# Last down projection with the activations as the stationary operand, the sample's products in four column groups, and the last norm along the rows of tokens

### Which function is being tuned?

```python
def layer_norm(x, g, b):
    mu = x.mean(-1, keepdims=True)
    var = jnp.square(x - mu).mean(-1, keepdims=True)
    return (x - mu) * lax.rsqrt(var + 1e-5) * g + b

def swiglu(x, wg, wu, wd):          # wg, wu: 1024 x 2816; wd: 2816 x 1024
    return (jax.nn.silu(x @ wg) * (x @ wu)) @ wd

x = layer_norm(alpha * x + swiglu(x, wg, wu, wd), g, b)     # every layer; 32-bit floats
```

### What was edited?

The last down projection takes the activations as the stationary operand and the weights, split into high and low parts, as the moving one, 512 columns at a time: for each of the 22 blocks of the hidden features three products on either half of the 1,024 outputs (`down_own`). The weights lie in the stream by hidden block, 8 tiles to each. The 8 sample tokens are padded to 32 and multiplied by the unsplit f32 weights, four products of 256 columns to each block, in four groups of 32 columns of the array (`down_sample`); they are taken ahead of the own tokens' products, since the low part is written over the unsplit weights. VectorE turns the residual to rows of tokens, the last norm runs along the rows with `bn_stats`, and gains and shifts come as a table of rows (1.4 MB). The diff, cut to its core:

```diff
@@ -85,7 +93,7 @@
 RING = 3
 BATCH = 3
 GROUPS = ([("ug", 8)] * 8 + [("q", 8)] * 4 + [("out0", 8)] * 8 + [("gu0", 8)] * (2 * NF) + [("dn0", NF)] * 8 + [("pd", 8)] * 4
-          + [("cb", 8)] * 12 + [("mix", 1)] * 4 + [("out1", 8)] * 8 + [("gu1", 8)] * (2 * NF) + [("dn1", NF)] * 8)
+          + [("cb", 8)] * 12 + [("mix", 1)] * 4 + [("out1", 8)] * 8 + [("gu1", 8)] * (2 * NF) + [("dn1", KT)] * NF)
 HTL = PT_ // 2
 WV_PARTS = ((0, 2), (2, 4), (4, 6), (6, KT))
 NUG = 8
@@ -126,7 +134,8 @@
 NATIVE = (False, True)
 SPLIT = [[FIRST[g] // HTL + n for n in range(NFOLD, 3 * NF * KT // HTL) if not NATIVE[i]] for i, g in enumerate((G_GU0, G_GU1))]
-SPLIT_NO = {hf: n for n, hf in enumerate(SPLIT[0] + SPLIT[1])}
+DOWN = [FIRST[G_DN1] // HTL + f for f in range(NF)]
+SPLIT_NO = {hf: n for n, hf in enumerate(SPLIT[0] + SPLIT[1] + DOWN)}
 HRING = 6
...
@@ -315,6 +324,17 @@
         Z, o = at("Z", z_at, [P, KT, N0])
         SQ, o = at("SQ", o, [P, KT, N0])
         assert o <= 229344
+        YM, o = at("YM", z_at, [P, D])
+        H8, o = at("H8", o, [P, NF, QUAD])
+        Y8, o = at("Y8", o, [P, 2 * P])
+        BN, o = at("BN", o, [P, 2, 6])
+        BN8, o = at("BN8", o, [P, 6])
+        MV, o = at("MV", o, [P, 2])
+        MV8, o = at("MV8", o, [P, 2])
+        RS, o = at("RS", o, [P, 2])
+        SD, o = at("SD", o, [P, 2])
+        S8, o = at("S8", o, [P, 8])
+        assert o <= z_at + 2 * KT * N0 * 4
         XA, o = at("XA", shared, [P, KT, N0])
         XB, o = at("XB", o, [P, KT, N0])
         PEXT, o = at("PEXT", o, [P, HT, PE_])
@@ -330,8 +350,10 @@
...
@@ -512,6 +534,20 @@
             return KT * sum(not native for native in NATIVE[:l // 2])
+        Y_MADE = len(DVE_TILES) * (len(DIRECT) - 1)
+        Y8_STEPS = 4
+        SHARED = D - 2 * P
+        HALF_IN, ALL_IN = G_DN1 + NF - 1, G_DN1 + NF
+        TURNS = 2 * HT * HT
+        KEPT = kept_before(3) + TURNS
+        B_SAMPLE, B_OWN, B_STAT = 4, (5, bank(G_DN1)), bank(G_DN1 + 1)
+        HIGH_EARLY = {NF - 4: (0, 1), NF - 3: (2,), NF - 2: (3, 4), NF - 1: (5,)}
+        LOW_EARLY = {NF - 3: (0,), NF - 2: (1, 2), NF - 1: (3,)}
+        SAMPLE_EARLY = {NF - 4: (0, 1), NF - 3: (2, 3), NF - 1: (4, 5, 6, 7)}
+
+        def final(name):
+            return FINAL[:, FIN[name]]
+
...
@@ -599,20 +635,26 @@
             for s in range(SLOTS_EARLY):
                 sp.dma_start(LFT[:, key_place(s):key_place(s) + P], SUMF[s * NH:(s + 1) * NH, :]).then_inc(lft_in, 16)
             sp.wait_ge(*chunk_used(NCK - 1))
+            cuts = (0, FIN["gain8"].start // 2, FIN["gain8"].start, F_ALL)
             for p in range(FIRST[G_OUT0] // PT_, NPAIR):
                 ring(p)
+                n = p - FIRST[G_OUT1] // PT_ - 2 * RING
+                if n in (0, 1, 2):
+                    sp.dma_start(FINAL[:, cuts[n]:cuts[n + 1]], t["final"][:, cuts[n]:cuts[n + 1]]).then_inc(final_in, 16)
             sp.wait_ge(w_in[slot(NPAIR - 1)], 16 * loads(NPAIR - 1))
             sp.wait_ge(pext_ready, NFOLD)
-            sp.wait_ge(phist_in, 16)
+            sp.wait_ge(late_hist_in, 32)
             sp.dma_start(t["pool"], PEXT[:, :, OWN:PE_]).then_inc(stored, 16)
             sp.wait_ge(y_ready, 2 * HT)
-            sp.wait_ge(yhist_in, 16)
             sp.dma_start(t["sconv"], YEXT[:, :, OWN:YE]).then_inc(stored, 16)
-            for lo, hi in ((0, HT), (HT, KT)):
-                for o in range(lo, hi):
-                    sp.wait_ge(*x_made(len(BEHIND), o))
-                sp.dma_start(t["y"][:, lo:hi, :], XB[:, lo:hi, 0:N1]).then_inc(y_stored, 16)
-            sp.wait_ge(y_stored, 16 * 2)
+            sp.wait_ge(pool_cen, Y8_STEPS)
+            sp.dma_start(t["y8"], Y8[:]).then_inc(y_stored, 16)
+            for j in range(2):
+                sp.wait_ge(x_ready[1], Y_MADE + j + 1)
+                if j:
+                    sp.wait_ge(pool_cen, Y8_STEPS + 1)
+                sp.dma_start(t["y"][:, HALVES * j:HALVES * (j + 1)], YM[:, HALVES * j:HALVES * (j + 1)]).then_inc(y_stored, 16)
+            sp.wait_ge(y_stored, 16 * 3)
             sp.wait_ge(stored, 16 * 2)
         @block.gpsimd
...
@@ -751,7 +793,19 @@
             if 2 not in DIRECT:
                 centre(2)
-            sums(3)
+            gp.wait_ge(x_ready[0], len(ACT_TILES) * (len(DIRECT) - 1))
+            gp.wait_ge(x_ready[1], len(DVE_TILES) * (len(DIRECT) - 1))
+            gp.memset(H8[:], 0.0).then_inc(pads_zero, 1)
+
+            gp.wait_ge(final_in, 16 * 3)
+            gp.wait_ge(rs_ready, len(BEHIND) + 1)
+            gp.tensor_scalar(Y8[:], Y8[:], S8[:, 0:1], RS[:, 1:2], ALU.subtract, ALU.mult).then_inc(pool_cen, 1)
+            gp.wait_ge(pool_cen, Y8_STEPS - 2)
+            gp.tensor_tensor(Y8[:], Y8[:], final("gain8"), ALU.mult).then_inc(pool_cen, 1)
+            gp.wait_ge(pool_cen, Y8_STEPS - 1)
+            gp.tensor_tensor(Y8[:], Y8[:], final("shift8"), ALU.add).then_inc(pool_cen, 1)
+            gp.wait_ge(x_ready[0], len(ACT_TILES) * (len(DIRECT) - 1) + 1)
+            gp.tensor_tensor(YM[:, SHARED:], YM[:, SHARED:], FINAL[:, FIN["shift"].start + SHARED:FIN["shift"].stop], ALU.add).then_inc(pool_cen, 1)
         @block.tensor
...
@@ -1156,12 +1206,54 @@
                 for i in range(NFOLD):
                     product(BEHIND[l] + i, lambda k: GZ[:, k, 0:n + 2], n + 2, gained if i == 0 else None)
+            def down_sample(f):
+
+                hf = DOWN[f]
+                pe.wait_ge(w_in[slot(hf // 2)], 16 * loads(hf // 2))
+                pe.wait_ge(h_ready, NF + f + 1)
+                raw = raw_half(place, hf).rearrange("p a b -> p (a b)")
+                for q in range(HT):
+                    m = pe.matmul(PS[QUAD * q:QUAD * (q + 1), B_SAMPLE, 0:2 * P], H8[:, f, :], raw[:, 2 * P * q:2 * P * (q + 1)], start=f == 0, stop=f == NF - 1)
+                m.then_inc(sample_made, 1)
+
+            def down_own():
+
+                def half_product(f, j):
+
+                    high = WHI[:, SPLIT_NO[DOWN[f]] % HRING].rearrange("p a b -> p (a b)")
+                    low = raw_half(low_place, DOWN[f]).rearrange("p a b -> p (a b)")
+                    out, cols = PS[:, B_OWN[j], :], slice(HALVES * j, HALVES * (j + 1))
+                    pe.matmul(out, H3[:, f, 0, :], high[:, cols], start=f == 0, stop=False)
+                    pe.matmul(out, H3[:, f, 1, :], high[:, cols], start=False, stop=False)
+                    return pe.matmul(out, H3[:, f, 0, :], low[:, cols], start=False, stop=f == NF - 1)
+
+                pe.wait_ge(taken, G_DN1 - NACC + 2)
+                for f in range(NF):
+                    pe.wait_ge(*low_made(SPLIT_NO[DOWN[f]]))
+                    pe.wait_ge(h_ready, NF + f + 1)
+                    if f < NF - 2:
+                        half_product(f, 0)
+                        half_product(f, 1).then_inc(acc_done, 1)
+                    if f % HT == 0:
+                        for m in range(f + 8, min(f + 8 + HT, NF)):
+                            down_sample(m)
+                    if f == NF - 2:
+                        pe.wait_ge(var_step, len(BEHIND) + 1)
+                        pe.wait_ge(final_in, 16 * 3)
+                        pe.matmul(PS[:, B_STAT, 0:2], final("mean"), MV8[:], start=True, stop=True).then_inc(stat_done, 1)
+                for j in range(2):
+                    half_product(NF - 2, j)
+                    half_product(NF - 1, j).then_inc(acc_done, 1)
+
             def ffn(i, g, n):
                 if NATIVE[i]:
                     product(g + NFOLD, lambda k: XA[:, k, 0:n], n, lambda k: pe.wait_ge(*x_made(2 * i, k)), 2)
                     for m in range(NFOLD + 2, 2 * NF):
                         product(g + m, lambda k: XA[:, k, 0:n], n)
-                    summed(2 * i + 1, lambda k: HN[:, k, 0:n], lambda k: pe.wait_ge(h_ready, NF * i + k + 1))
+                        if m % 2:
+                            for f in SAMPLE_EARLY.get(m // 2, ()):
+                                down_sample(f)
+                    down_own()
                     return
                 split_product(g + NFOLD, X2, n, lambda k: pe.wait_ge(x2_ready, kept_before(2 * i) + k + 1), 2)
                 for m in range(NFOLD + 2, 2 * NF):
...
@@ -1383,20 +1475,34 @@
                     act.wait_ge(h_full, NF * i + f + 1)
                     act.copy(H2[:, f, 0:n], HID[:, f % 2, 0:n]).then_inc(h_hi, 1)
+                def hidden_high(f):
+                    if f == 0:
+                        act.wait_ge(pads_zero, 5)
+                    act.wait_ge(h_full, NF * i + f + 1)
+                    act.copy(H8[:, f, QUAD - NQ:], HID[:, f % 2, OWN:n])
+                    act.copy(H3[:, f, 0, :], HID[:, f % 2, 0:OWN]).then_inc(h_hi, 1)
+
                 def copy_low(p):
                     act.wait_ge(acc_done, p + 1)
                     act.copy(LOWS[:, p % NACC, 0:n], PS[:, bank(p), n:2 * n]).then_inc(low_out, 1)
                 if NATIVE[i]:
                     for f in range(NF):
-                        if NF * i + f >= 2:
```

(144 more changed lines are left out.)

5 lines of the change are left out of this document (removed).

### What did one profiled run look like?

One profiled execution on the slowest core, in us unless ns is written; L12 is line 12 of the kernel. 1 busy time (PEld: TensorE's weight loads), 2 busy tenths in 40 slices (PEclk: granted clock), 3 DMA queues, 4 the chain that ended last, 5 costly groups with the idle time before them and its releaser, 6 DMA issues.

```text
span 506.4 us, 10584 instructions; the slowest of 8 cores (504.2 to 506.4 us)
## 1 busy us (share of the span) xinstructions
PE 491.8 (97%) x4337; PEld 477.1 (94%) x4337; DVE 273.3 (54%) x576; ACT 199.5 (39%) x450; POOL 110.1 (22%) x168
## 2 busy tenths in 40 slices
PE   6999999999999999999999999999999999999992
PEld 5999999999867899999999999999999999999992
DVE  0177988647757738999888565495343000000004
ACT  0345431254457754888787555310232000010002
POOL 2009988867010064000000012100220000000120
PEclk9999999999999999999999999999999999999997
DMA  8999230123071766788887767999897988885921
GB/s 223 316 318 254 71 126 2 49 61 87 1 256 32 241 217 215 252 270 276 257 265 252 247 217 218 295 301 307 283 293 258 302 282 297 281 272 193 308 64 44
DMA packets 19904, 107.64 MB, mean 213 GB/s; under 512 B 3924, under 2 KB 5844, under 8 KB 8336
## 3 DMA queue, kind: packets, MB, share of 16 engines
q1 hardware_dynamic: 18560, 104.03, 64.1%
q0 software_dynamic: 1296, 2.94, 2.1%
HBM read 105.49 MB, written 1.43 MB: 211 GB/s over the span
## 4 chain that ended last, share of the span: by engine, by line
PE 94%; DVE 3%; DMA 1%; ACT 1%; issue 0%; SPq 0%; ACTq 0%; DVEq 0%
PE PS L768 38%; PE PS L795 17%; PE PS L796 7%; PE PS L819 6%; PE PS L820 6%; PE PS L821 6%; PE PS L807 3%; PE PS L1056 2%; PE PS L1043 1%; DMA RINGW<-in_w_start 1%; PE PS L812 1%; PE PS L779 1%; PE PS L847 1%; PE PS L1025 1%; DVE Z L1776 1%; PE PS L1127 0%
## 5 line engine op out<-in xcount | busy, mean ns | idle before, releaser
L1445 DVE TENSOR_TENSOR RINGL<-RINGW,WHI 128x1024 fp32r<-128x1024 f32 x61 | 73.7, 1222 | 16.1 <-ACT WHI L1342 16.1
L795 PE MATMUL PS<-X,WHI 128*128 128x302 f32 x320 | 80.6, 342 | 0.1
L796 PE MATMUL PS<-X,RINGL 128*128 128x152 f32 x320 | 74.9, 234 | 0.0
L768 PE MATMUL PS<-XA,RINGW 128*128 128x136 f32 x640 | 74.4, 278 | 0.0
L768 PEld LDWEIGHTS PS<-XA,RINGW 128*128 128x128 f32 x640 | 74.3, 189 | 0.0
L1342 ACT CAST WHI<-RINGW 128x1024 fp32r<-128x1024 f32 x62 | 63.9, 1045 | 0.0
L796 PEld LDWEIGHTS PS<-X,RINGL 128*128 128x128 f32 x320 | 61.2, 191 | 0.0
L795 PEld LDWEIGHTS PS<-X,WHI 128*128 128x128 f32 x320 | 60.3, 189 | 0.3 <-DVE X L1759 0.2
L731 POOL TENSOR_TENSOR SUMS<-Z 128x151 f32<-128x151 f32 (+1 forms) x4 | 2.0, 497 | 220.4 <-DVE Z L1705 126.3
L795 PE MATMUL PS<-H,WHI 128*128 128x302 f32 x176 | 44.3, 342 | 0.0
L1806 DVE TENSOR_TENSOR HN<-PS,SL 128x136 f32<-128x136 f32 x20 | 6.0, 300 | 65.4 <-PE PS L768 64.7
(11 more groups left out here) (318 smaller groups left out, 997.0 us busy)
## 6 DMA issues: line engine op xcount, KB each, us to landing
RINGW<-in_w_stream SPq DMA_DIRECT2D x83, 1024.0 KB, 5.5
RINGQ<-in_w_stream SPq DMA_DIRECT2D x3, 1024.0 KB, 16.3
RINGW<-in_w_start SPq DMA_DIRECT2D x5, 512.0 KB, 9.7
WVRAW<-in_w_v SPq DMA_DIRECT2D x4, 520.0 KB, 17.4
WKRAW<-in_w_k SPq DMA_DIRECT2D x2, 1024.0 KB, 23.6
XCBRAW<-in_x_keys SPq DMA_DIRECT2D x1, 1536.0 KB, 28.9
XCCRAW<-in_x_keys SPq DMA_DIRECT2D x1, 1536.0 KB, 7.1
CST<-in_consts SPq DMA_DIRECT2D x1, 950.0 KB, 27.8
```

The costliest lines, as they stand in the source:

```text
L768: m = pe.matmul(PS[:, bank(g), 0:n], weight(i), x(k), start=k == 0, stop=k == GROUPS[g][1] - 1)
L795: pe.matmul(PS[:, bank(g), 0:2 * n], WHI[:, no % HRING, i % HTL, :], x[:, k, 0:2 * n], start=k == 0, stop=False)
L796: m = pe.matmul(PS[:, bank(g), 0:n + n % 2], low_place(i // PT_)[:, i % PT_, :], x[:, k, 0:n + n % 2], start=False, stop=k == last)
L1445: return dve.tensor_tensor(out, raw, hi.bitcast(F32), ALU.subtract)
```

### How long did it take before?

| what | value |
|---|---|
| time, median of 3 runs | 509.14 us (508.81 to 509.37) |
| time of the profiled execution | 508.18 us |
| span of its slowest core | 506.4 us (all cores 504.2 to 506.4) |
| TensorE busy | 491.8 us, 97% of the span |
| VectorE busy | 273.3 us, 54% |
| ScalarE busy | 199.5 us, 39% |
| GpSimd busy | 110.1 us, 22% |
| moved by DMA | 107.64 MB, 213 GB/s in the mean |
| share of the chain of waits | TensorE 94%, VectorE 3%, DMA 1%, ScalarE 1% |

### Faster or slower?

Slower: a run takes 5.0% more time than it did.

| | before | after |
|---|---|---|
| time | 509.25 us (508.81 to 509.55, 4 runs) | 535.21 us (532.57 to 536.34, 4 runs) |
| span of the slowest core in the profiled execution | 506.4 us | 532.7 us (core 1; the others 520.4 to 531.2) |
| TensorE busy | 491.8 us, 97% | 503.8 us, 95% |
| VectorE, ScalarE busy | 273.3, 199.5 us | 313.9, 225.1 us |

The ratio is 1.0503, with an interval of 1.0462 to 1.0545: the change costs 26.0 us. The cores, within 2.2 us of each other before, now lie 12.3 us apart.

The account below looks back on a forecast made before the run. TensorE was taken to set the time in the last feed-forward stage. Products -1.0, stops for reloads +15.2 and tail -2.7 summed to +11.5 us, so 520.6; it predicted 520.5 us, 80% range 511.5 to 526.

Parts of the forecast that it names:

- Stops of 15.2 us: Last down projection: TensorE waits about 4.1, 4.5, 4.5 us after f = 0, 4, 8, and some 2.1 for weight 21.
- The 5.2 to 5.6 us put down for a load: Weight ring, last down projection: time from a load's issue to landing, up to 8.8 us in company.
- The step that failed: Sum for the whole change: products -1.0, stops +15.2, tail -2.7, giving +11.5 us.
- Products 1 us less: Last down projection: 132 own products 29.9 us plus 22 sample sets 9.9 us, together 39.8 against 40.9.
- Tail 2.7 us less: Last product to second store: about 4.2 us instead of 6.9; the store itself stays.
- The way to the other side: Down-stage loads land before they are wanted, stops vanish; shorter products and tail give 505.5 us; faster given 0.13.

### Why was the prediction half right?

The forecast was 520.5 us, slower, with 511.5 to 526 as its range; measured were 535.21 us. The direction and the place were right, the size was not, and the range missed the time by 9 us.

- **The cause, as measured.** The down projection waits for weights that it has released itself. After the own tokens' products of block f (0, 4, 8) it takes the sample's products of blocks f+8 to f+11, but the ring holds only six pairs of half-slots, and block f+11 lies in the pair whose load block f has just released. On core 1, the slowest, the load took 5.9 to 6.9 us, the stops add up to 16.3 us, and behind each of them TensorE ran at half its clock for a while, which cost 11.9 us more. With the same products in the same groups of four, but four blocks nearer, so that the load of each group's farthest block had been released four blocks earlier, the kernel took 508.0 us beside 507.65 of the kernel before: all 26 us are gone. With the sample's products taken one block at a time it took 512.0 us, and with nothing but the waits for the same loads added to that, 535.1 us.
- **Stops of 15.2 us: right.** They were 12.3 to 17.9 us on the eight cores, 15.5 in the mean. The parts agree less well: behind blocks 0, 4, 8 and 12 core 1 stood 4.3, 4.4, 3.8 and 3.65 us where 4.1, 4.5, 4.5 and 2.1 were forecast. The 5.2 to 5.6 us put down for a load were the shortest and the median of one core before; the medians of the others reached 7.0. Up to 1.6 us of the stops lie ahead of the stage, at the sample's product of block 1, which the forecast had not counted.
- **The step that failed: the sum priced every product at the full clock.** It had no term for what a stop does to the products behind it. Behind the stops of core 1, which add up to 3.65 to 4.4 us at each of four places, the granted clock was 0.50 (1.2 GHz), and products of 512 columns started 0.42 us apart instead of 0.23, for 4.8 us behind the first stop of core 1 (465.9 to 470.7 us) and again behind the others. By busy time times (1 - clock) this cost 3.3 to 11.9 us, by core. With the stops filled by 50 products whose sums nobody reads, everything else unchanged, the clock stayed at 1.00 on seven of the eight cores and the kernel took 526.55 us: 8.7 us less, with more work done. The section "HAM oscillation — how this bites in real kernels" of the Trainium skill's page "TensorE: Matmul & The Clock Gate" describes this: waits for DMA between short bursts of products throttle the array's clock, so that each burst starts at half rate. This trace agrees on core 1, with 0.50 in the windows behind its stops, though the products between them ran for some 8 us; on core 2 the clock stayed at 1.00 behind the last three stops, of 1.5 to 1.7 us. It would have been the term to add.
- **"Products 1 us less": wrong by a small term.** At the full clock the own tokens' 132 products took 0.231 us each, 30.5 us (29.9 forecast), the sample's 22 sets 0.43 us each, 9.5 us (9.9 forecast). But each change from the 128x128 to the 128x32 shape and back costs 0.34 us more, seen where single sets stand between own products (1.23 us where 0.89 were due). The change has seven groups, 2.4 us. The sum is 42.4 us against 41.0 before: 1.4 us more, not 1 us less. One f32 product of 136 columns took 0.232 us before (40.9 us for 176), so one of 256 is an estimated 0.44; the four of a set pass together in 0.43 us. That four pass in the time of one is the four tiles that the page "TensorEngine Tiling (Array Packing)" of the Trainium skill lists for 128x32, section "Available Configurations"; the trace agrees, with that 0.43 us.
- **Tail 2.7 us less: 3.0 measured, by two misses that cancel** (10.25 us before, 7.3 after, from the last down product to the end of the span on core 1). The engines' part up to the last store became 2.0 us shorter, not 2.7, and 0.9 us more came behind the issue of that store, which the forecast left as it was.
- **The sum for the slowest core:** stops 16.3, lower clock 11.9, products and changes of shape 1.4, tail -3.0: 26.6 us of the 28.0 by which this core's span grew (504.7 to 532.7). Of the 1.4 us left some 0.5 are products that also the kernel without stops took longer over than counted here (1.8 to 2.1 us and not 1.4); the rest was not traced.
- **The way to the other side** was that loads land before they are wanted, for 505.5 us. That kernel exists with the sample's groups four blocks nearer, and is level with the kernel before, not 3.6 us faster: from the start of the gate and up products to the end of the last down product its two cores without any stop took 117.0 and 117.3 us where it was 115.2 before, 1.8 and 2.1 us more and not 1 us less, most of it the changes of shape (seven groups, 2.4 us). With 3.0 us less of tail about 1 us of gain is left, which lies within the interval of the comparison (1.4 us less to 0.7 us more).

### What carries over to other kernels?

When work is hoisted ahead in a stream that comes through a ring, count which slot the farthest piece lies in and which instruction releases that slot: if it is the one just ended, the engine waits for a whole load, here 6 us less the work still at hand, each time. Price a stop of TensorE twice, once for its length and once for the half clock behind it (here 16 us of stops and up to 12 us of clock on the slowest core), and remember that the second part differs by core and by execution, and that the slowest core sets the time. Gather products of a narrow shape into groups: each change of shape and back cost 0.34 us.

### What did the runs show of the hardware?

- What the lower clock costs does not follow the length of the stops: in one execution 3.3 to 11.9 us were lost to it on eight cores with 12.3 to 17.9 us of stops; core 3 lost 10.8 us with 15.2 us of stops, core 7 7.3 us with 17.9. The core that lost least there, core 2, was the slowest in another execution of the same kernel. Core 2 lost nothing after its last three stops of 1.5 to 1.7 us. A program whose cores end within 2.2 us of each other came to lie 12.3 us apart.
- TensorE can be kept at the full clock through a wait by products whose result nobody reads: 50 of them, 11.6 us, took 8.7 us off the time. Where 3.2 us of stop were left, on one core, the clock still fell to 0.50 behind it.
- 512 columns of fp32r cost 0.231 us at the full clock and 0.43 at half; 384 columns 0.17. On VectorE `bn_stats` over 512 elements of a row took 0.69 us, as much as the sum ahead of it.
